# Where the running sums of the pooling groups stand, and how their readiness is signalled

## The diff under test

The running sums of group g are computed directly after the keep of the block that completes the group's three tiles of u: after blocks 1, 2, 4 and 5 of the eight. Each group ends with a drain and a signal of its own, and TensorE waits for the signal of a group before that group's products. The turns of the last rows of u stand within the projection, behind its units 14, 21 and 29. The group weights are loaded one group at a time, each with its own semaphore: groups 0 and 1 to free columns of the work buffer after the eighth unit of the kernel's work and ahead of the projection's weights, groups 2 and 3 after the projection's end where all four went before. A buffer (mvT) moves by 40 columns to make room.

```diff
-        mvT = work[:, 10600:10600 + MH * MEM].rearrange("p (h t) -> p h t", t=MEM)
+        mvT = work[:, 10560:10560 + MH * MEM].rearrange("p (h t) -> p h t", t=MEM)
...
-        grpw = creg[:, 0:12 * 384]
+        grpw = [work[:, 11584 + g * 1152:][:, 0:1152] for g in range(2)] + [creg[:, g * 1152:(g + 1) * 1152] for g in range(2)]
...
+        U_ROWS_OUT = (14, 21, 29)
...
+            def group_weights(g):
+                src = inp["pool_grp_w"][0, g].rearrange("(k p) n -> p k n", p=128)
+                sp.dma_start(grpw[g].rearrange("p (k n) -> p k n", n=384), src).then_inc(s_grp_loaded[g], 16)
+
+            sp.wait_ge(s_unit_done, 8)
+            for g in (0, 1):
+                group_weights(g)
             matrix("ua", inp["w_in_a"][0])
             after_weights("ua")
-            gw = inp["pool_grp_w"][0].rearrange("g (k p) n -> p (g k) n", p=128)
-            sp.dma_start(grpw.rearrange("p (q n) -> p q n", n=384), gw).then_inc(s_grp_loaded, 16)
+            for g in (2, 3):
+                group_weights(g)
...
             memory(0)
-            gemm_x("ua", beside=memory_rows(0), unrolled=1)
+            memory_turned = memory_rows(0)
+            def rows_of_u(n):
+                memory_turned(n)
+                if n in U_ROWS_OUT:
+                    q = U_ROWS_OUT.index(n)
+                    pe.wait_ge(s_acc_free, BLOCKS["mem0"] + 2 * q + 2)
+                    b = tp_open()
+                    for j in range(4):
+                        mm = trans(tp[0:23, b, j * 128:(j + 1) * 128], u[:, 4 * q + j, SEQ - PBUF:T], ident)
+                    mm.then_inc(s_tp_ready, 1)
+                    up(cnt, "tp_ready")
+            gemm_x("ua", beside=rows_of_u, unrolled=2)
             blocks_out()
 
-            for q in range(3):
-                b = tp_open()
-                for j in range(4):
-                    mm = trans(tp[0:23, b, j * 128:(j + 1) * 128], u[:, 4 * q + j, SEQ - PBUF:T], ident)
-                mm.then_inc(s_tp_ready, 1)
-                up(cnt, "tp_ready")
-            pe.wait_ge(s_grp_loaded, 16)
-            pe.wait_ge(s_pooled, up(cnt, "pooled"))
             for g in range(4):
+                pe.wait_ge(s_grp_loaded[g], 16)
+                pe.wait_ge(s_pooled, up(cnt, "pooled"))
                 for m in range(PG):
...
-            gemm("ua", keep(u, T))
-
-            for g, w in enumerate(POOL_W):
+            def pool_mix(g):
+                w = POOL_W[g]
                 x = u[:, PG * g:PG * (g + 1), 0:SEQ]
                 d = dT[:, PG * g:PG * (g + 1), :]
                 cur = 0
...
-            dve.drain().then_inc(s_pooled, 1)
-            up(cnt, "pooled")
+                dve.drain().then_inc(s_pooled, 1)
+            def kept_and_mixed(i, s, b):
+                keep(u, T)(i, s, b)
+                n = NS * i + s
+                if n in (1, 2, 4, 5):
+                    pool_mix((1, 2, 4, 5).index(n))
+            gemm("ua", kept_and_mixed)
```

More of the change, by code:

```diff
@@ L273, in trunk_program @@
         s_gelu_in = sem("gelu_in")
-        s_grp_loaded = sem("grp_loaded")
+        s_grp_loaded = [sem(f"grp_loaded{g}") for g in range(4)]
         s_h_ready = sem("h_ready")
@@ L414, in trunk_program @@
         O2 = O1 + 12 * 120
-        grpw = creg[:, 0:12 * 384]
+        assert O2 <= 10560 and 11584 + 6 * 384 == WORK
+        grpw = [work[:, 11584 + g * 1152:][:, 0:1152] for g in range(2)] + [creg[:, g * 1152:(g + 1) * 1152] for g in range(2)]
         kvT = work[:, O0:O0 + 24 * T].rearrange("p (c t) -> p c t", t=T)
@@ L996, in _ @@
                     for k in range(PG):
-                        q = g * PG + k
-                        w = grpw[:, q * 384 + m * 128:][:, 0:128]
+                        w = grpw[g][:, k * 384 + m * 128:][:, 0:128]
                         mm = mmul(sc[:, b, 0:T], w, dT[:, g * PG + k, :], start=(k == 0), stop=(k == PG - 1))
@@ L1494, in _, with rows_of_u @@
             memory(0)
-            gemm("ua", beside=memory_rows(0), unrolled=1)
-            for q in range(3):
-                to_stage(23)
+            memory_turned = memory_rows(0)
+            def rows_of_u(n):
+                memory_turned(n)
+                if n in U_ROWS_OUT:
+                    to_stage(23)
+            gemm("ua", beside=rows_of_u, unrolled=2)
+            rows_of_u(29)
             prompt_heads([("mem", h) for h in range(MH)])
```

## The program it belongs to

```python
h = rmsnorm(x, g_mix[0])
u = h @ w_in_a[0]                     # 2048 -> 1536 pooled columns + 512 memory queries
full = concat([buf, u[..., :1536]], 1)
cs = cumsum(full)
for g, w in enumerate((2, 4, 8, 16)):  # four groups of 384 columns
    win_sum = cs[... + w] - cs[...]    # trailing window of w tokens
    d = win_sum / minimum(pos + 1, w) - full[:, 15:, group g]
    outs.append(d @ w_grp[g])          # 384 x 384
z = concat(outs) * scale
mo = mem_attend(u[..., 1536:], mem_kv[0])
x = x + concat([z, mo]) @ w_out[0]     # then a SwiGLU FFN
```

## Baseline

| | |
|---|---|
| median of 3 runs | 3617.07 us |
| the profiled execution's own time | 3609.28 us |
| its span | 3607.5 us |
| PE busy | 3419.3 us (95%) |
| DVE busy | 1961.8 us (54%) |
| ACT busy | 1255.5 us (35%) |
| granted TensorE clock, mean | 0.942 of full |
| granted clock, 200 to 240 us | 0.70 |
| PE busy, 200 to 240 us | 16.03 us |
| DVE busy, 200 to 240 us | 25.41 us |

### Its profile

One profiled execution on the slowest core, in us unless ns is written; L12 is line 12 of the kernel. 1 busy time (PEld: TensorE's weight loads), 2 busy tenths in 40 slices (PEclk: granted clock), 3 DMA queues, 4 the chain that ended last, 5 costly groups with the idle time before them and its releaser, 6 DMA issues.

```text
span 3607.5 us, 61900 instructions
## 1 busy us (share of the span) xinstructions
PE 3419.3 (95%) x25611; PEld 3283.0 (91%) x25611; DVE 1961.8 (54%) x2599; ACT 1255.5 (35%) x1831; POOL 536.1 (15%) x574
## 2 busy tenths in 40 slices
PE   5969999999999999899999999999999999999997
PEld 5969999999999999888988888888889999999996
DVE  5552678746885555525233232433345878557864
ACT  4412433333333444315333332111223433333332
POOL 0000000000000000101255562256630000000000
PEclk8986999999999999959999997789989999999998
DMA  6532677667776555521655554556656676567753
GB/s 186 183 128 94 191 195 198 192 198 216 209 193 201 185 176 169 161 84 39 160 150 159 157 161 138 140 159 169 177 146 187 166 185 180 173 186 183 186 161 97
DMA packets 635075, 596.63 MB, mean 165 GB/s; under 512 B 20398, under 2 KB 579450, under 8 KB 634247
## 3 DMA queue, kind: packets, MB, share of 16 engines
q1 hardware_dynamic: 590191, 432.87, 42.1%
q0 software_dynamic: 44720, 161.43, 15.4%
HBM read 586.59 MB, written 25.08 MB: 170 GB/s over the span
## 4 chain that ended last, share of the span: by engine, by line
PE 88%; DVE 4%; issue 2%; DMA 2%; ACT 1%; PEld 1%; another core or an unknown queue 1%; SPq 0%; PEldq 0%; POOL 0%; DVEq 0%; ACTq 0%; POOLq 0%
PE acc L704 20%; PE acc L705 19%; PE acc L706 19%; PE acc L1081 4%; PE acc L1137 4%; PE sc L1120 4%; PE acc L1083 3%; PE acc L1082 3%; PE tp L1073 3%; PE acc L1102 2%; PE sc L1039 1%; PE sc L1045 1%; PEld sc L956 1%; DVE kTL L2113 1%
## 5 line engine op out<-in xcount | busy, mean ns | idle before, releaser
L704 PE MATMUL acc<-xH,wH 128*128 128x264 f32 (+1 forms) x4480 | 1282.2, 286 | 39.8 <-DVE xL L1775 31.5
L705 PE MATMUL acc<-xL,wH 128*128 128x264 f32 (+1 forms) x4480 | 1275.9, 285 | 0.0
L706 PE MATMUL acc<-xH,wL 128*128 128x264 f32 (+1 forms) x4480 | 1274.9, 285 | 0.0
L1726 DVE TENSOR_TENSOR wL<-wraw,wH 128x1024 fp32r<-128x1024 f32 (+2 forms) x816 | 904.1, 1119 | 674.9 <-ACT wH L1330 669.7
L1330 ACT CAST wH<-wraw 128x1024 fp32r<-128x1024 f32 (+2 forms) x816 | 785.2, 964 | 1200.2 <-PE acc L706 1117.9
L704 PEld LDWEIGHTS acc<-xH,wH 128*128 128x128 f32 x4480 | 849.7, 190 | 41.9 <-issue 41.6
L705 PEld LDWEIGHTS acc<-xL,wH 128*128 128x128 f32 x4480 | 850.5, 190 | 0.2
L706 PEld LDWEIGHTS acc<-xH,wL 128*128 128x128 f32 x4480 | 848.0, 189 | 0.0
L2113 DVE TENSOR_TENSOR kTL<-tp,kTH 128x512 fp32r<-128x512 f32 x256 | 177.0, 692 | 598.9 <-ACT kTH L1540 441.5
L704 PE MATMUL acc<-hidH,wH 128*128 128x264 f32 x1408 | 400.2, 284 | 8.1 <-DVE wL L1726 8.1
L706 PE MATMUL acc<-hidH,wL 128*128 128x264 f32 x1408 | 399.8, 284 | 0.0
(11 more groups left out here) (337 smaller groups left out, 3577.0 us busy)
## 6 DMA issues: line engine op xcount, KB each, us to landing
wraw<-in_w_gu SPq DMA_DIRECT2D x176, 1024.0 KB, 8.9
wraw<-in_w_down SPq DMA_DIRECT2D x64, 768.0 KB, 6.5
wraw<-in_w_down SPq DMA_DIRECT2D x64, 640.0 KB, 5.7
wraw<-in_w_out SPq DMA_DIRECT2D x32, 1024.0 KB, 8.2
wraw<-in_w_kv SPq DMA_DIRECT2D x24, 1024.0 KB, 6.9
wraw<-in_w_mem_kv SPq DMA_DIRECT2D x16, 1024.0 KB, 6.8
wraw<-in_w_in_a SPq DMA_DIRECT2D x16, 1024.0 KB, 7.0
ring<-in_cache_mem_kv SPq DMA_DIRECT2D x32, 512.0 KB, 11.4
```

Of the source, the lines that this page charges most:

```text
L704: mmul(o, wh[:, k, m, :], high(kk), start=first, stop=False)
L705: mmul(o, wh[:, k, m, :], low(kk), start=False, stop=False)
L706: mm = mmul(o, wl[:, k, m, :], high(kk), start=False, stop=last)
L1726: v.tensor_tensor(lo, raw, hi.bitcast(F32), ALU.subtract).then_inc(s_split, 1)
```

## Timing with the edit

Change in run time: -0.85%.

The changed kernel took 3591.57 us (median of 20 runs, 3556.14 to 3626.41) against 3615.82 us before (median of 20, 3598.88 to 3680.84): 24.25 us less. Their ratio is 0.9915, with a 95% interval of 0.9891 to 0.994 (21.7 to 39.4 us of 3615.82), so the kernel is faster by clearly more than 0.3%; it leaves out the runs over 1.5% above the fastest of their kernel, more of them of the changed one, and the plain quotient of the two medians is 0.9933.

The account below looks back on a forecast made before the run. The first layer was taken as bound by the matrix engine, except where it waits for the vector engine's sums after the projection. 23.3 us from the earlier start plus 2.2 made 25.5 us less: 3591.5 us, between 3582 and 3601.

Parts of the forecast that it names:

- The main cause: After the first input projection: the matrix engine stands still until 232.59 us while the vector engine forms four running sums.
- The join: After the projection's last keep: group matmuls start earlier, 23.3 us gained, and run faster, 2.2 us; together 25.5 us less.
- the wait before the group products: Before the group matmuls: start near 209.3 us instead of 232.59, 23.3 us gained.
- a standstill in the projection: In the projection: the matrix engine waits 1.4 us for a low part ready at 196.5 us, wanted near 195.2.
- The clock's share: In the twelve group tiles: 18.63 us with a low clock at first would become 16.0; 2.2 us added.
- Three sums hide, the fourth does not quite: In the projection: sums of about 4.5, 5.6 and 6.7 us hide; the last, 7.8 us, costs 1.4 us.
- The slot, the keep and the low part: In the projection: 11.6 us per slot, 0.7 per keep, 1.2 per low part; 6 us of vector time free.
- 0.8 us that the third sum was to hand on: In the projection: about 0.8 us of delay carried over from the third running sum, ahead of the fourth.
- The weights: At the group matmuls: two groups' weights come early, the others in time, as six tiles run before they are wanted.

## Review

### Why the prediction was right

The time was forecast at 3591.5 us, 25.5 less than the median then known (3617.07), and measured at 3591.57, 24.25 less than the median of twenty runs of before. That the two totals agree to 0.1 us is luck, since single runs spread over 70 us; the terms below are what was right. In them a block is a slot of 256 output columns of the projection, its keep is VectorE's taking it out of the accumulator, and a low part is what VectorE prepares of the weights for TensorE.

**The main cause.** TensorE no longer stands still while VectorE forms the running sums. From the start of the last keep of the projection to the first maximum of the memory heads took 45.1 and 44.6 us in two traces of the kernel before, and 18.02 us in both traces of the changed one: 26.9 us less on average. With the sums alone put back behind the projection the same stretch took 42.6 us and the whole gain was gone (3617.9 us against 3615.0, ratio 1.0028, interval 0.9997 to 1.0059). The projection gives 2.3 us of it back. That leaves 24.6 us, which is 0.68% of 3616 us and agrees with the quotient of the medians, 0.9933, and with the interval of the ratio, 21.7 to 39.4 us.

**The join.** The argument counted as gain the wait before the group products (they had started at 232.59 us and would start at 209.3) and added 2.2 us because twelve tiles that had taken 18.63 us would take about 16.0 without an idle spell ahead of them. (The two lengths differ by 2.6; why it took 2.2 it doesn't say.) They took 16.29, at a granted clock of 1.00, which is 2.4 GHz. Without the 1.4 us that it charged for a standstill in the projection, the forecast gain in the join was 26.9 us, as measured. The clock's share has its own check: with all group weights loaded behind the projection, TensorE idled 9.2 us there and the products took 18.33 us at a granted clock of 0.88. On this the Trainium skill, "TensorE: Matmul & The Clock Gate", section "What's actually happening", says that the halved clock is the default, and that activity of the engine lifts it; the trace agrees, with 18.33 us behind the idle spell and 16.29 without one.

**Three sums hide, the fourth does not quite.** This was forecast at 1.4 us of standstill. The trace shows one, of 0.9 us, for the low part behind the fourth sum; with that sum moved one slot later it vanished and the stretch from block 1 to the last keep was 1.0 us shorter (69.77 against 70.79). The slot, the keep and the low part were as forecast; the size was 0.4 to 0.5 us too large. The term that was mis-sized is 0.8 us that the third sum was to hand on to the keep of block 5. It handed on nothing: that keep started 48.30 us after the keep of block 1, and 48.29 us after it where no sum stood in the slots, as VectorE had caught up with four low parts in a row. Against this stand some small delays that weren't charged, so that the low part ended at 196.07 us and not 196.5, while TensorE came to it at 195.33 and not 195.2.

**A term was missing.** The three turns (transposes on TensorE) of the last rows of u had stood behind the projection, under the long sums, where they cost nothing. Within the projection TensorE does them in its own full time. With the sums taken out of the slots again but the turns left in, the stretch from block 1 to the last keep was 69.84 us, where before it was 68.5: 1.3 us for the turns. The prediction did not charge them, and it is this, with the smaller standstill, that makes 24.6 us of the forecast 25.5: two small errors against each other.

**The weights.** It was argued that two groups' weights come early and the others in time. That held: the last two transfers were issued at 208.5 and 209.0 us and landed 3.9 and 5.1 us later, by about 214 us, and TensorE turned to their groups at 217.50. More hung on it than the prediction said. With all of them in one transfer behind the projection, as before the change, the products started 9.1 us after the last keep and the join was 10.4 us longer (28.40 against 18.02). Before the change this wait lay hidden under the sums, as the same transfer landed 9.0 us after 207.0 and the products waited until 232.59. Had the weights stayed behind, it would have come to light and eaten two fifths of the gain.

**The signal per group.** One wait for all four signals left the join at 18.02 us: the fourth sum ends 14 us before the last keep, so no products wait for any of the signals. With the sums behind the projection the signals, with the weights of two groups loaded early, let two of twelve tiles run early, and the join was 2 to 2.5 us shorter than before. So the second half of the change, the signal per group, brings nothing beside the first.

**The clock behind the join.** In the first pair of traces the heads and keys after the join took 4.4 us longer in the changed kernel. Of this 3.3 us are the keys, as the granted clock fell to half 6 us after their first turn and not 10. A second pair gave it the other way round, 6 us in the kernel before and 9 to 10 in the changed one, so this part is no cost of the change. The other 1.1 us are the heads: they took 12.57 us at the full clock in both traces of before, and 13.72 and 13.68 us at a granted clock of 0.88 in both of the changed kernel. With the fourth sum one slot later, and the same join of 18.02 us, they took 12.57 us again. So a short join doesn't bring the dip by itself; whether the changed kernel has it always or had it twice by chance isn't shown. If always, 23.5 us are left of the 24.6.

What stays open: whether the code far behind the join (some 3275 us of it, the same in both) is touched at all. In six traces of the changed kernel and its variants it took 3267.8 to 3285.7 us, in two of the kernel before 3263.7 and 3275.7; the ranges overlap, and two traces of either kernel can't tell (their means differ by 12.5 us, the changed kernel the longer). The whole runs say more: their interval, 21.7 to 39.4 us gained, leaves room for a loss of some 3 us there, or for a further gain of up to 15.

### What to carry to other kernels

Where the matrix engine waits for a string of vector operations behind a product, look for the part of the product that already completes each operation's input, and for the free time of the vector engine in each slot there (here 6 us of 11.6). Put the longest operation where nothing is queued behind it: one slot later the fourth sum cost nothing. Before moving one wait, look for the next one under it (here a 9.1 us transfer), and charge what moves from an idle stretch into a full one, such as the three turns. Finer signals help only if the engine that empties the accumulator is not itself still busy with the work that is being signalled.

### What the runs showed of the hardware

The moment at which the granted clock falls, in a stretch of transposes and one-column matmuls, is not the same in two runs of one kernel: 4 to 10 us after the first turn in the eight traces, with PE recorded as busy nearly throughout (9.70 of the 9.94 us ahead of the fall in the first trace of before, and 6.00 of 6.24 us in the first of the changed kernel). A tile of keys starts every 1.28 us at the full clock (the turns at 248.75 and 250.03) and every 2.45 us at half, so this alone moves a run by 3 to 3.5 us (32.0 and 35.5 us for the sixteen tiles in the two traces of before, 35.3 and 32.2 in those of the changed kernel). The Trainium skill, "TensorE: Matmul & The Clock Gate", section "What's actually happening", says that the gate judges activity in a rhythm of its own that does not restart with the kernel; the two traces of each kernel, with the fall at about 6 and about 10 us, fit this, but a rhythm isn't shown by them.

Over the whole program the granted clock moves the time more than the change does. Twenty runs of the changed kernel reach from 3556.1 us at a mean granted clock of 0.952 to 3626.4 us at 0.932, and the same code behind the join took between 3263.7 and 3285.7 us. A single run of 3589.8 us hid a join that was 10.4 us longer. Stage lengths repeated within 0.05 us in the two traces of a kernel where the granted clock was 1.00 (68.51 and 68.50, 70.79 and 70.81, 18.02 twice), so a change of 25 us in 3600 is better judged by its stages than by one total.
